# PEER routing weights: scattered into DRAM by indirect DMAs and read back tile by tile, in place of one-hot matmuls

### What is the reference?

```python
def peer_ffn(h, w_q, sub_keys, peer_u, peer_v):
    bsz, seq, d = h.shape
    xt = h.reshape(bsz * seq // PEER_BLOCK, PEER_BLOCK, d)

    def block(xb):
        q = jnp.einsum('td,de->te', xb, w_q).reshape(PEER_BLOCK, PEER_HEADS, 2, PEER_QDIM // 2)
        s = jnp.einsum('thpk,pnk->thpn', q, sub_keys).astype(jnp.float32)
        s_top, i_top = lax.top_k(s, PEER_TOPK)
        cand = (s_top[:, :, 0, :, None] + s_top[:, :, 1, None, :]).reshape(PEER_BLOCK, PEER_HEADS, PEER_TOPK * PEER_TOPK)
        cand_idx = (i_top[:, :, 0, :, None] * PEER_NKEYS + i_top[:, :, 1, None, :]).reshape(PEER_BLOCK, PEER_HEADS, PEER_TOPK * PEER_TOPK)
        g_top, pos = lax.top_k(cand, PEER_TOPK)
        expert = jnp.take_along_axis(cand_idx, pos, axis=-1)
        g = jax.nn.softmax(g_top, axis=-1)
        u = jnp.take(peer_u, expert, axis=0)
        act = jax.nn.gelu(jnp.einsum('thkd,td->thk', u, xb).astype(jnp.float32), approximate=False)
        vv = jnp.take(peer_v, expert, axis=0)
        return jnp.einsum('thk,thkd->td', (g * act).astype(xb.dtype), vv)

    return lax.map(block, xt).reshape(bsz, seq, d)
```

### Which lines change?

The weights are no longer built on the chip's engines. Each PEER layer has a DRAM tensor of 16384 x 256 weights. 32 DMAs of 512 KB from the SyncE queue, woven into the weight stream of an earlier stage, fill it with zeros. When the experts are chosen, VectorE computes for each choice the address in that tensor, and GpSimd issues 256 indirect DMAs for a layer, each of which adds one fp32 for each of 128 tokens to its address. After each head (32 DMAs) GpSimd waits for all of them to land. Then GpSimd reads the tensor back as 128 tiles of 128x256, through eight buffers, and VectorE multiplies each tile of activations by it shortly before the down tile that uses it. The activations are now laid out expert tile by expert tile, contiguous in tokens; before, the tokens of a tile were 51 or 77 elements apart. The up tiles use other PSUM banks, so that ScalarE's first three down splits can be made beside the last up tiles.

```diff
+EXPERTS = 128 * 128
+CLEARS, WEIGHT_BUFFERS = 32, 8
+CLEAR_AFTER = {POS[FIRST["mlstm"]] + 2 * n: (0, n) for n in range(CLEARS)} | {POS[FIRST["sb"]] + 4 + n: (1, n) for n in range(CLEARS)}
...
+        peer_weights = [nc.dram_tensor(f"peer_weights{l}", (EXPERTS * T, 1), fp32) for l in range(2)]
...
-        acts_early = arena[:, 0:EARLY * T].rearrange("p (t j) -> p t j", j=EARLY)
-        acts_late = arena[:, EARLY * T:ROUTE].rearrange("p (t j) -> p t j", j=128 - EARLY)
+        acts_all = arena[:, 0:ROUTE].rearrange("p (j t) -> p j t", t=T)
...
         def routing_pool(l):
-            pool.wait_ge(pr_cols_out, 2 * (l + 1))
-            pool.wait_ge(tiles_used, FIRST[f"down{l}"])
-            for q in range(STEPS):
-                if q >= 2:
-                    pool.wait_ge(pr_ohi_r, 2 * (STEPS * l + q - 1))
-                pool.tensor_tensor(pr_diff[:, q % 2], iotas(STEP), chosen(0, q, 0, STEP, 0), ALU.subtract).then_inc(pr_diff_r, 1)
+
+            pool.wait_ge(pr_chosen, l + 1)
+            pool.wait_ge(weights_cleared, 16 * CLEARS * (l + 1))
+            for h in range(8):
+                if h:
+                    pool.wait_ge(pr_scattered, 16 * 16 * TB * (8 * l + h))
+                for k in range(16):
+                    for tb in range(TB):
+                        n = 128 * tb + 16 * h + k
+                        pool.indirect_dma_start(peer_weights[l].ap(), bass.IndirectOffsetOnAxis(ap=pr_at[:, n:n + 1], axis=0), pr_weight[:, n:n + 1], None,
+                                                compute_op=ALU.add).then_inc(pr_scattered, 16)
+            pool.wait_ge(pr_scattered, 16 * 16 * TB * 8 * (l + 1))
+            tiles = peer_weights[l].ap().rearrange("(j p t) a -> j p (t a)", p=128, t=T)
+            for j in range(128):
+                if j >= WEIGHT_BUFFERS:
+                    pool.wait_ge(pr_weighted, 128 * l + j - WEIGHT_BUFFERS + 1)
+                elif j == 3:
+                    pool.wait_ge(tiles_used, FIRST[f"down{l}"])
+                pool.dma_start(pr_ring[j % WEIGHT_BUFFERS], tiles[j]).then_inc(weights_full[j % WEIGHT_BUFFERS], 16)
...
+            after_dve(dve.scalar_tensor_tensor(out=place, in0=chosen[1], scalar=128.0, in1=chosen[0], op0=ALU.mult, op1=ALU.add))
+            after_dve(*[dve.tensor_scalar(place[:, 128 * tb:128 * tb + 128], place[:, 128 * tb:128 * tb + 128], float(T), pr_token[:, tb:tb + 1],
+                                          ALU.mult, ALU.add) for tb in range(TB)])
+            after_dve(dve.tensor_copy(pr_at, place))
...
+            dve.wait_ge(weights_cleared, 16 * CLEARS * (l + 1))
...
+            def weigh(j, i=0):
+                dve.wait_ge(weights_full[j % WEIGHT_BUFFERS], i * (16 * BODY // WEIGHT_BUFFERS) + 16 * ((128 * l + j) // WEIGHT_BUFFERS + 1))
+                if isinstance(i, int):
+                    dve.wait_ge(activated_ready, 128 * l + j + 1)
+                dve.tensor_tensor(acts(j, i), acts(j, i), pr_ring[j % WEIGHT_BUFFERS], ALU.mult).then_inc(pr_weighted, 1)
 
             def down_rest(j, i=0, row=None):
-                if not (isinstance(i, int) and j < 3):
-                    rest(dve, td + j, i, BODY)
+                rest(dve, td + j, i, BODY)
+                if not isinstance(i, int) or j < 127:
+                    weigh(j + 1, i)
...
                 eng.dma_start(ring[:, slot(pos), :], src).then_inc(tile_full[slot(pos)], 16)
+                if isinstance(i, int) and pos in CLEAR_AFTER:
+                    l, n = CLEAR_AFTER[pos]
+                    if n == 0:
+                        eng.wait_ge(zeros_set, l + 1)
+                    eng.dma_start(peer_weights[l].ap().rearrange("(n p e) a -> n p (e a)", n=CLEARS, p=128)[n], edge_b).then_inc(weights_cleared, 16)
```

More of the change, by code:

```diff
@@ L109, in build @@
         ident = sbuf("ident", [128, 128])
-        iota = sbuf("iota", [128, 128])
         stat = sbuf("stat", [128, 256])
@@ L173, in build @@
         consts_in = sem("consts_in")
+        zeros_set = sem("zeros_set")
+        weights_cleared = sem("peer_weights_cleared")
+        weights_full = [sem(f"peer_weights_full{s}") for s in range(WEIGHT_BUFFERS)]
         x_in = sem("x_in")
@@ L1003, in build @@
         pr = Place(start=EARLY * T, end=ROUTE)
-        pr_sk, pr_iota16 = pr(2, 128), pr(16)
+        pr_sk, pr_token = pr(2, 128), pr(TB)
         pr_q, pr_s, pr_s2 = pr(2, T), pr(2, TB, 128), pr(TB, 128)
@@ L1021, in build @@
         pr_sum = pr(2, TB * 8)
[L1023 to L1035, removed]
-        def acts(j, i=0):
[L1038 to L1046, removed]
+        pr_at, pr_weight = edge_a[:, 0:2 * 128].bitcast(u32), edge_a[:, 2 * 128:4 * 128]
+        pr_spare = hTsplit[:].bitcast(fp32).rearrange("p a c t -> p (a c) t")
+        pr_ring = [edge_a[:, T * n:T * n + T] if n < 3 else pr_spare[:, n] for n in range(WEIGHT_BUFFERS)]
+        (pr_par, pr_q_out, pr_scored, pr_s_out, pr_topped, pr_chosen, pr_exp_in, pr_exp, pr_scattered, pr_weighted) = (sem("peer_" + s) for s in (
+            "params_in", "q_out", "scored", "scores_out", "topped", "chosen", "exp_in_ready", "exp_ready", "scattered", "weighted"))
+        def acts(j, i=0):
+            return acts_all[:, j, :] if isinstance(i, int) else acts_all[:, bass.ds(i * BODY + j, 1), :].rearrange("p a t -> p (a t)")
         def peer_pool(l):
@@ L1050, in peer_pool @@
             pool.dma_start(pr_sk, io["sub_keys"][l]).then_inc(pr_par, 16)
-            pool.dma_start(pr_iota16, io["iota"][:, 0:16]).then_inc(pr_par, 16)
+            pool.dma_start(pr_token, io["token"]).then_inc(pr_par, 16)
             rests_pool(FIRST[f"peer{l}q"] + 3, 13)
@@ L1089, in up @@
                     pe.wait_ge(activated_ready, i * BODY + (128 * l + j - 2))
[L1090 to L1099, removed]
+                lin_cols(tu + j, ps[:, 3 + j % 3, 0:T], i, BODY)
             for j in range(HEAD + BODY):
@@ L1104, in peer_pe @@
                     score(15)
-                if j == HEAD + 10:
-                    places_turned()
             with pe.Fori(0, 2) as i:
@@ L1110, in peer_pe @@
                     if k == 0 and l == 0:
-                        mod_sum_pe(5, edge_b, 3, i)
+                        mod_sum_pe(5, edge_b, 0, i)
             for j in range(HEAD + 3 * BODY, 128):
@@ L1114, in peer_pe @@
                 if j == HEAD + 3 * BODY:
[L1115 to L1128, removed]
+                    mod_sum_pe(13 if l else 7, edge_b, 0)
             def down(j, i=0, start=False, stop=False, tb=None):
@@ L1133, in down @@
                     pe.wait_ge(hidden_ready, i * BODY + (128 * l + j + 1))
+                    if start:
+                        pe.wait_ge(activated_ready, 128 * l + 127)
                 w = wsplit[:, (td + j) % SPLITS]
@@ L1184, in activate @@
                 act.wait_ge(tiles_used, i * BODY + (tu + j + 1))
-                act.activation(acts(j, i), ps[:, j % 3, 0:T], ACT.Gelu).then_inc(activated_ready, 1)
+                act.activation(acts(j, i), ps[:, 3 + j % 3, 0:T], ACT.Gelu).then_inc(activated_ready, 1)
                 high(tu + j + 3, i, BODY)
@@ L1197, in peer_act @@
                     exps()
[L1198 to L1201, removed]
             with act.Fori(0, 2) as i:
@@ L1204, in peer_act @@
                     activate(HEAD + BODY + k, i)
[L1205 to L1215, removed]
             def hidden_top(j, i=0):
+                act.wait_ge(pr_weighted, i * BODY + (128 * l + j + 1))
                 if not (isinstance(i, int) and j < 3):
@@ L1221, in hidden_top @@
                 act.activation(hidden[:, j % 3, HIGH, :], acts(j, i), ACT.Copy).then_inc(hidden_high, 1)
-            act.wait_ge(pr_routed, STEPS * (l + 1))
-            for j in range(3):
-                hidden_top(j)
+            for j in range(HEAD + 3 * BODY, 128):
+                activate(j)
+                if j >= 125:
+                    hidden_top(j - 125)
             for j in range(3, 3 + 2 * BODY):
@@ L1302, in peer_dve @@
             after_dve(dve.reciprocal(pr_sum[:, 1], pr_sum[:, 0]))
-            dve.tensor_tensor(g, e, pr_sum[:, 1].unsqueeze(2).broadcast_to([128, 16, 16]), ALU.mult).then_inc(pr_chosen, 1)
+            chosen = [pr_sel[:, n].rearrange("p a c -> p (a c)") for n in range(2)]
+            after_dve(dve.scalar_tensor_tensor(out=place, in0=chosen[1], scalar=128.0, in1=chosen[0], op0=ALU.mult, op1=ALU.add))
+            after_dve(*[dve.tensor_scalar(place[:, 128 * tb:128 * tb + 128], place[:, 128 * tb:128 * tb + 128], float(T), pr_token[:, tb:tb + 1],
+                                          ALU.mult, ALU.add) for tb in range(TB)])
+            after_dve(dve.tensor_copy(pr_at, place))
+            dve.tensor_tensor(pr_weight.rearrange("p (n k) -> p n k", k=16), e, pr_sum[:, 1].unsqueeze(2).broadcast_to([128, 16, 16]),
+                              ALU.mult).then_inc(pr_chosen, 1)
             def up_rest(j, i=0):
@@ L1317, in peer_dve @@
                         if k == 2:
-                            mod_out_dve(5, 3, i)
```

(38 more changed lines are left out.)

### What does the profiler show before the change?

How to read it: one execution, slowest core, us unless ns; L and a number is a source line. 1 busy time by engine, 2 the same in 40 slices (tenths; PEclk the granted TensorE clock), 3 DMA queues, 4 the chain that set the end, 5 groups by cost and what they waited for, 6 DMA issues and landing times.

```text
span 3071.7 us, 46990 instructions
## 1 busy us (share of the span) xinstructions
PE 2723.1 (89%) x16536; PEld 2431.0 (79%) x16536; DVE 1981.2 (64%) x2985; ACT 1537.0 (50%) x2332; POOL 734.7 (24%) x341
## 2 busy tenths in 40 slices
PE   4878999996899998698999996899998679976898
PEld 3768999995688887578999995688887569865797
DVE  5467975549877773327974449766664566677566
ACT  3324545556565554465545556566553434353443
POOL 2625830005200004225830005200007130043100
PEclk9959999999999999789999999999999789988899
DMA  5633557750277774113556540255555145532454
GB/s 199 213 116 136 183 191 240 236 191 21 98 252 250 252 249 145 55 38 135 181 197 213 181 157 21 83 192 192 193 189 172 42 140 185 178 106 86 146 187 139
DMA packets 134681, 489.85 MB, mean 159 GB/s; under 512 B 15480, under 2 KB 15560, under 8 KB 134400
## 3 DMA queue, kind: packets, MB, share of 16 engines
q1 hardware_dynamic: 131904, 480.31, 46.2%
q0 software_dynamic: 2624, 7.48, 0.9%
HBM read 486.68 MB, written 1.05 MB: 159 GB/s over the span
## 4 chain that ended last, share of the span: by engine, by line
PE 67%; DVE 22%; ACT 5%; issue 2%; DMA 2%; POOL 2%; SPq 0%; DVEq 0%; ACTq 0%; POOLq 0%
PE ps L219 62%; DVE arena L1296 4%; DVE arena L1331 3%; POOL weight_split L244 2%; DMA weight_ring<-in_stream 2%; DVE arena L1342 2%; ACT arena L364 1%; ACT weight_split L235 1%; DVE hT_split L1335 1%; PE ps L565 1%; DVE weight_split L244 1%; DVE arena L557 1%; PE ps L1126 1%; DVE arena L1299 1%; DVE arena L1265 1%
## 5 line engine op out<-in xcount | busy, mean ns | idle before, releaser
L219 PE MATMUL ps<-hT_split,weight_split 128*128 128x256 f32 x8832 | 1099.6, 286 | 32.8 <-DVE hT_split L388 13.7
L219 PEld LDWEIGHTS ps<-hT_split,weight_split 128*128 128x128 f32 x8832 | 1088.2, 195 | 41.5 <-issue 22.1
L244 DVE TENSOR_TENSOR weight_split<-weight_ring,weight_split 128x1024 fp32r<-128x1024 f32 x575 | 706.5, 1231 | 554.7 <-ACT weight_split L235 554.3
L235 ACT ACTIVATE weight_split<-weight_ring 128x1024 fp32r<-128x1024 f32 x800 | 847.4, 1061 | 302.5 <-PE ps L219 258.0
L219 PE MATMUL ps<-weight_split,hidden_split 128*128 128x512 f32 x3840 | 891.5, 392 | 20.8 <-DVE hidden_split L695 13.2
L219 PEld LDWEIGHTS ps<-weight_split,hidden_split 128*128 128x128 f32 x3840 | 721.1, 189 | 169.4 <-issue 19.6
L244 POOL TENSOR_TENSOR weight_split<-weight_ring,weight_split 128x1024 fp32r<-128x1024 f32 x225 | 561.0, 2505 | 722.2 <-ACT weight_split L235 665.0
L219 PE MATMUL ps<-weight_split,hT_split 128*128 128x512 f32 x1344 | 331.3, 408 | 43.2 <-POOL weight_split L244 35.5
L219 PEld LDWEIGHTS ps<-weight_split,hT_split 128*128 128x128 f32 x1344 | 263.2, 198 | 110.1 <-POOL weight_split L244 33.1
L1185 ACT ACTIVATE arena<-ps 128x256 f32<-128x256 f32 (+1 forms) x256 | 168.5, 658 | 363.3 <-PE ps L219 363.3
L1221 ACT ACTIVATE hidden_split<-arena 128x256 fp32r (+1 forms) x256 | 175.7, 688 | 301.3 <-PE ps L219 290.8
(11 more groups left out here) (326 smaller groups left out, 1774.0 us busy)
## 6 DMA issues: line engine op xcount, KB each, us to landing
weight_ring<-in_stream SPq DMA_DIRECT2D x912, 512.0 KB, 3.4
x<-in_x SPq DMA_DIRECT2D x1, 1024.0 KB, 4.9
arena<-in_ln_mix_g POOLq DMA_DIRECT2D x2, 512.0 KB, 6.5
arena<-in_ln_mix_b POOLq DMA_DIRECT2D x2, 512.0 KB, 7.8
arena<-in_ln_ffn_g POOLq DMA_DIRECT2D x2, 512.0 KB, 4.2
arena<-in_ln_ffn_b POOLq DMA_DIRECT2D x2, 512.0 KB, 5.2
out<-x SPq DMA_DIRECT2D x2, 512.0 KB, 2.6
arena<-in_ml_hnorm POOLq DMA_DIRECT2D x1, 512.0 KB, 8.2
```

The source lines that it names most:

```text
L219: mm = pe.matmul(out_, stationary(s_part), moving(m_part), start=start and n == 0, stop=stop and n == 2, skip_group_check=True)
L235: act.activation(wsplit[:, n % SPLITS, HIGH, :], ring[:, slot(POS[n]), :], ACT.Copy).then_inc(high_ready, 1)
L244: eng.tensor_tensor(w[:, REST, :], ring[:, slot(POS[n]), :], w[:, HIGH, :].bitcast(fp32), ALU.subtract).then_inc(split_ready, 1)
```

### What were the times without the change?

| | us |
|---|---|
| time, median of 3 runs (range) | 3075.12 (3073.24 to 3075.86) |
| the profiled execution, its own time | 3073.63 |
| its span | 3071.7 |
| PE busy | 2723.1 (89%) |
| DVE busy | 1981.2 (64%) |
| ACT busy | 1537.0 (50%) |
| POOL busy | 734.7 (24%) |
| chain that ended last, by engine | PE 67%, DVE 22%, ACT 5% |
| DRAM read, written | 486.68 MB, 1.05 MB |

### Faster or slower?

Change in run time: +16.2%.

With the change the kernel takes 3576.70 us (median of 8 runs, 3563.50 to 3579.31); the kernel before takes 3075.67 us (median of 8 runs, 3073.24 to 3084.33). The ratio is 1.162, with a 95% interval of 1.1603 to 1.1638: about 501 us slower. The profiled execution has a span of 3576.7 us, against 3071.7 us before.

A forecast was written before the change was run, and what follows sets the result against it. TensorE was taken to set the pace in up and down tiles, with weight building between them. Down tiles starting 49 us earlier a layer save 98 us, other costs add 30: 3075 - 98 + 30 = 3007 us, range 2890 to 3280.

The forecast's parts named there:

- TensorE's gap: Between up and down tiles of each PEER layer: the 119.6 us of weight building go, a floor of 239 us for both.
- the scatter would hide under the up tiles: GpSimd, idle from 417 to 688 us in layer 0, hides the first 262 us of its serial chain there.
- the term of the scatter: GpSimd, each layer: 256 indirect DMAs at 1.2 us plus eight landing waits at 2.5 us, 327 us, ending at 753.5.
- the products of activations and weights would stay off the path: Down tiles: products add about 0.35 us a tile to VectorE, busy 275 of 369 us, so they cost no time.
- the 30 us for clears and a cold restart: Clears and scattered packets sharing DMA engines with the weight stream, and PE restarting after about 70 us idle: 15 us a layer.
- The way to the other side: At 2.0 us per indirect DMA the scatter takes 532 us, the kernel about 3415 us; slower as a whole had 0.40.
- The break-even: Price of one indirect DMA on GpSimd at which the change neither gains nor loses: 1.4 us.

### Why was the prediction wrong?

The prediction was 3007 us, faster by 68 us; the kernel takes 3577 us, slower by 501 us.

- **The main cause is the serial issue of 256 indirect DMAs a layer on GpSimd.** In layer 0 that took 574.4 us, from 437.9 to 1012.3 us, and the up tiles above it ended at 699.2 us, so the other engines stood still for 319 us, where the building of the weights had cost 119.6 us. Two layers make +399 of the +505 us between the two spans. With the indirect DMAs alone left out the kernel took 2932.6 us, 644 us less, and the down tiles began where the up tiles ended.
- **That TensorE's gap would be removed, and that the scatter would hide under the up tiles, was right as a mechanism.** The gap did go in the run without indirect DMAs, all of it. With them, 261 us of the 574 us are hidden under the up tiles, as foreseen (262 us).
- **The step that failed is the term of the scatter, 256 x 1.2 + 8 x 2.5 = 327 us** (256 indirect DMAs and eight waits for their landing). The 1.2 us were about twice the 0.54 us of a plain small DMA's issue, a guess with no row of an indirect DMA under it. Measured, by parts, in layer 0: 256 x 1.55 us = 397 us for the DMAs themselves; 0.30 us from each to the next, 78 us, which the sum did not have; 75 us for DMAs held up by VectorE, which it did not have; and 24 us for waits for landing and other pauses, near the 20 us of the sum. Together 574 us, 247 us more than the term; layer 1's scatter took 571 us, 244 us more. These 492 us are most of the 570 us between the forecast and the measured time; 79 us are the slower down tiles (below).
- **What makes an indirect DMA dear is the addition and a price of the instruction, not the number of elements.** With 64 elements in place of 128 it took 1.41 us in place of 1.55 us; with a plain write in place of the addition 0.97 us. If the price is linear in the elements, all 128 cost about 0.28 of the 1.55 us (an estimate from these two figures). At 0.97 us the scatter of layer 0 took 345 us, close to the prediction's 327 us; but in that run the other engines stood nearly still meanwhile, and the kernel took 3581 us all the same.
- **What holds the indirect DMAs up under the up tiles is VectorE's subtraction, not a lack of DMA bandwidth.** Most of them took 2.58 us there: they started when VectorE's subtraction of two SBUF operands (1.23 us) had 1.15 us left, and took 1.03 us more than 1.55 us. All 155 of the 512 DMAs that took more than 1.65 us started while such a subtraction ran, and their extra time is what it had left, mostly less 0.11 to 0.13 us; two started in its last 0.12 us and were not held up, nor was any of the 355 that started with VectorE idle. A DMA that starts just ahead of a subtraction takes 1.55 us, beside the same stream. Plain DMAs were not held up: 40 of the read-back's started with more than 0.2 us left of a two-input operation of VectorE, and none took over 0.57 us. 2.58 + 0.30 us is 2.88 us, the period of an up tile, so that once caught a DMA is followed by others that are caught too. With the subtraction taken off VectorE, and the stream as fast, the kernel took 3430.7 us, 146 us less, and 14 of 256 DMAs in layer 0 were held up in place of 79; 132 us of the 146 are shorter scatters. The Trainium skill, page "SBUF — State Buffer", section "Who interferes with whom", says that a VectorE instruction with two SBUF inputs contends with a GpSimd instruction that reads SBUF, and calls the pair of ports that they share an exclusive lock. The trace agrees for the indirect DMAs that come second, as just told. It does not for VectorE coming second: 29 subtractions started while an indirect DMA ran, two of them within 0.01 us of its start, and none took more than 1.26 us, so they did not wait for the DMA's 1.55 us to end.
- **That the products of activations and weights would stay off the path was wrong, and cost 79 us.** The prediction compared VectorE's load with the stage's length, 275 of 369 us; the load stayed small (289 of 397 us). But VectorE's product of the next tile stood behind the subtraction of this one, ScalarE's hidden copy (the high part of the weighted activations) waited for it, and ScalarE's next weight copy stood behind that: a ring of 3.16 us a tile through both engines, above TensorE's pace of some 2.8 us. Layer 0's down tiles went from 361.8 to 397.1 us, layer 1's from 354.2 to 398.1 us. With the two calls in VectorE's order changed over, they took 362.3 and 352.5 us, and the kernel 3494.2 us.
- **Of the 30 us for clears and a cold restart, about 10 us are seen, ahead of layer 0's up tiles, and next to nothing at the restart.** Layer 0's up tiles begin at 261.8 us in place of 251.4 us, and in all six traces with the clears they begin between 258.1 and 264.0 us. In the stage ahead of them, where half the clears stand in the weight stream's queue, the DMA rate is 248 GB/s against 183 before, and VectorE waits 34.7 us for weights in place of 23.3; that the clears are the cause was read from there and not tried alone. The 15.6 us ahead of the end of layer 1's up tiles cannot be laid to the other half: 13.8 of them lie between layer 0's down tiles and layer 1's up tiles, a stretch of 246.1 us in this trace and of 233.0 to 245.5 us in the five others with the same clears, against 232.3 us before. After 319 us idle at a granted clock of 0.50 (the 1.2 GHz level) TensorE lost next to nothing: with the order of the products changed over, the granted clock was 0.58 in the first 6 us behind that gap and 1.00 from there, and the down tiles took 362.3 us, against 361.8 us before.
- **The way to the other side that the prediction named was the right one.** It put 2.0 us on an indirect DMA and had 3415 us; the measured pace, 574.4 us for 256, waits included, is 2.24 us each, and the slower down tiles came on top, so that the measured 3577 us lie beyond that rival as well as beyond the range's upper end of 3280 us. The chance of 0.40 that it had as a whole was too small for a term with no row of its own. The break-even that it worked out, 1.4 us a DMA, leaves out the 15 us a layer that it counted against the change elsewhere; with them it is 1.33 us. Either was already exceeded by the 1.55 us of an undisturbed DMA, before the 0.30 us behind it.

### What carries over to other kernels?

Price the instruction that the change multiplies before anything else: a plan with hundreds of small GpSimd DMAs in a row stands or falls with one number, which the profile of a kernel without them cannot give, so measure one first, with the gap behind it and beside the neighbour engine that it will run with. An engine that is idle is room only for as many instructions as fit into it end to end: 261 us of room took 95 of 256 DMAs. And a new operation on an engine with spare time can still set the pace, by its place in that engine's order: look for rings through two engines, and put what the other one waits for first.

### What did the runs show of the hardware that was not expected?

- An indirect DMA of 128 fp32 in 128 partitions, from GpSimd, occupied its issuer for 1.55 us with an addition and 0.97 us without, plus 0.30 us to the next; with 64 elements and an addition 1.41 us. A plain DMA of 128 KB took 0.54 us there.
- Such a DMA with an addition makes many more packets. The GpSimd queue had 88608 packets in the kernel after, 55840 with 64 elements, 31264 with plain writes and 14880 without the 512 DMAs: 144, 80 and 32 packets for each DMA. Why the addition costs its issuer 0.58 us was not tried further.
- While plain scattered writes were issued every 1.27 us, TensorE issued one matmul in about 2.8 us, VectorE was busy for 31 and ScalarE for 18 of 350 us, and the DMA engines moved 31 GB/s at a share of 0.11. The slower issue with the addition, one in 1.86 to 2.88 us, did nothing of the kind: 266 of 272 us busy on TensorE. The cause stays open.
- ScalarE and VectorE became faster at the same work with the contiguous layout: ScalarE's activation of an up tile took 384 ns on average, where it took 658 ns into elements that lay 51 or 77 apart, and its hidden copies went from 688 to 417 ns; VectorE's subtraction of the hidden copy went from 631 to 419 ns. The layout was not changed alone, and the up tiles got no shorter by it (437.4 against 436.9 us in layer 0).
